# Delta rule: decayed queries, w and tail-decayed keys for one token block instead of two

### Which function is being tuned?

```python
w = t_inv @ (k_beta * jnp.exp(gc)[..., None])
q_dec = q * jnp.exp(gc)[..., None]
k_tail = k * jnp.exp(g_last[..., None] - gc)[..., None]

def step(state, inp):
    q_n, u_n, w_n, a_n, kt_n, gl_n = inp
    v_new = u_n - w_n @ state
    o_n = q_n @ state + a_n @ v_new
    state = state * jnp.exp(gl_n)[..., None, None] + jnp.swapaxes(kt_n, -1, -2) @ v_new
    return state, o_n
```

### What was edited?

`qdec`, `kbe`, `qdecT` and `wT` now hold four tiles, those of the second block; `ktail` holds four, those of the first. Each scaling on POOL is one instruction instead of two, each of the two copies on ACT one instead of two, and TensorE does four transposes and four w products per group instead of eight. The semaphores and their counts are the same.

```diff
-    kbe, qdec = eight("kbe", 0), eight("qdec", 4)
+    kbe, qdec = four_heads("kbe", 0), four_heads("qdec", 4)
-    attnT, wT = eight("attnT", 28), eight("wT", 32)
+    attnT, wT = eight("attnT", 28), four_heads("wT", 32)
-    qdecT, ktail = eight("qdecT", 36), eight("ktail", 40)
+    qdecT, ktail = four_heads("qdecT", 36), four_heads("ktail", 40)
...
-                scaled(g, 0, qdec, egc)
+                scaled(g, 0, qdec, egc, 1)
...
-                scaled(g, 2, kbe, ebeta)
-                scaled(g, 2, ktail, etail)
+                scaled(g, 2, kbe, ebeta, 1)
+                scaled(g, 2, ktail, etail, 0)
...
-                for b in range(TB):
-                    i = act.copy(qdecT[:, 4 * b:4 * b + 4, :], four(4 + b))
-                i.then_inc(sem("qdT_ready"), 1)
+                act.copy(qdecT, four(4)).then_inc(sem("qdT_ready"), 1)
...
-                        for bb in range(TB):
-                            i = act.copy(wT[:, 4 * bb:4 * bb + 4, :], four(4 + bb))
-                        i.then_inc(sem("wT_ready"), 1)
+                        act.copy(wT, four(4)).then_inc(sem("wT_ready"), 1)
...
-                for m in range(8):
-                    i = pe.transpose(bank[4 + m // 4][:, m % 4 * P:(m % 4 + 1) * P], qdec[:, m, :], ident)
+                for h in range(GH):
+                    i = pe.transpose(bank[4][:, h * P:(h + 1) * P], qdec[:, h, :], ident)
...
-                for m in range(8):
-                    i = pe.matmul(bank[4 + m // 4][:, m % 4 * P:(m % 4 + 1) * P], kbe[:, m, :], TT[:, m, :], start=True, stop=True)
+                for h in range(GH):
+                    i = pe.matmul(bank[4][:, h * P:(h + 1) * P], kbe[:, h, :], TT[:, 4 + h, :], start=True, stop=True)
```

More of the change, by code:

```diff
@@ L142, in eight, with four_heads @@
         return at(name, 8 * P, W0 + kb)[:, :].rearrange("p (n f) -> p n f", n=8)
-    kbe, qdec = eight("kbe", 0), eight("qdec", 4)
+    def four_heads(name, kb):
+        return at(name, GH * P, W0 + kb)[:, :].rearrange("p (n f) -> p n f", n=GH)
+    kbe, qdec = four_heads("kbe", 0), four_heads("qdec", 4)
     oall = [at(f"oall{n}", TB * 512, W0 + 12 + 4 * n)[:, :].rearrange("p (b d) -> p b d", b=TB) for n in range(2)]
@@ L599, in _, with scaled @@
             pool.wait_ge(sem("y_stored"), 64)
-            def scaled(g, src0, dst, fac):
-                for b in range(TB):
[L602 to L607, removed]
+            def scaled(g, src0, dst, fac, b):
+                s_ = qk[:, 4 * b + src0:4 * b + src0 + 2, :].unsqueeze(2).broadcast_to([P, 2, 2, P])
+                f_ = fac[:, b * VH + g * GH:b * VH + g * GH + GH].rearrange("p (k r) -> p k r", r=2)
+                f_ = f_.unsqueeze(3).broadcast_to([P, 2, 2, P])
+                d_ = dst.rearrange("p (k r) f -> p k r f", r=2)
+                pool.tensor_tensor(d_, s_, f_, ALU.mult).then_inc(sem("scaled"), 1)
             def even_columns(g, lv):
@@ L1976, in new_values @@
                         if b:
-                            i = pe.matmul(o_, wT[:, m, :], S[:, h, :], start=False, stop=True)
+                            i = pe.matmul(o_, wT[:, h, :], S[:, h, :], start=False, stop=True)
                     i.then_inc(sem("v_psum"), 1)
@@ L2005, in _ @@
                         if b:
-                            i = pe.matmul(o_, qdecT[:, m, :], S[:, h, :], start=False, stop=True)
+                            i = pe.matmul(o_, qdecT[:, h, :], S[:, h, :], start=False, stop=True)
                     i.then_inc(sem("o_psum"), 1)
```

### What did one profiled run look like?

One profiled execution on the slowest core, in us unless ns is written; L12 is line 12 of the kernel. 1 busy time (PEld: TensorE's weight loads), 2 busy tenths in 40 slices (PEclk: granted clock), 3 DMA queues, 4 the chain that ended last, 5 costly groups with the idle time before them and its releaser, 6 DMA issues.

```text
span 1547.4 us, 35141 instructions
## 1 busy us (share of the span) xinstructions
PE 1512.2 (98%) x15735; PEld 898.8 (58%) x15735; DVE 547.7 (35%) x763; ACT 378.0 (24%) x605; POOL 185.6 (12%) x182
## 2 busy tenths in 40 slices
PE   8999999999999998999999999999999999999997
PEld 7778888777878787733444444345344344444444
DVE  5754445576857666412111012021021011110221
ACT  5544443474646463200000000000000000000000
POOL 0100000125433425101001000000010010010000
PEclk9999999999999999999999999999999999999999
DMA  9337555543241405479999999999999999999991
GB/s 346 104 119 239 186 186 178 187 136 112 79 137 56 135 1 219 181 283 393 420 417 420 412 410 420 416 410 421 402 419 419 409 419 419 406 420 418 407 421 60
DMA packets 113099, 450.40 MB, mean 291 GB/s; under 512 B 11136, under 2 KB 42400, under 8 KB 82240
## 3 DMA queue, kind: packets, MB, share of 16 engines
q1 hardware_dynamic: 109424, 437.10, 71.9%
q0 software_dynamic: 3536, 11.14, 1.8%
HBM read 440.87 MB, written 7.34 MB: 290 GB/s over the span
## 4 chain that ended last, share of the span: by engine, by line
PE 89%; DVE 7%; ACT 1%; DMA 1%; issue 1%; POOL 1%; SPq 0%; POOLq 0%; DVEq 0%; ACTq 0%
PE banks L2050 37%; PE banks L2065 19%; PE banks L1537 8%; PE banks L1539 7%; PE banks L1538 7%; DVE cvall L1224 3%; PE banks L1966 2%; DVE wlo L1023 1%; PE banks L1956 1%; PE banks L1947 1%; DMA raw<-in_attn_w_qkv_dram 1%; PE banks L2004 1%; PE banks L1666 1%; PE banks L1975 0%; PE banks L1918 0%
## 5 line engine op out<-in xcount | busy, mean ns | idle before, releaser
L2050 PE MATMUL banks<-ring,xg 128*32 128x512 f32 (+1 forms) x6144 | 581.1, 539 | 0.0
L2050 PEld LDWEIGHTS banks<-ring,xg 128*32 128x32 f32 x6144 | 198.8, 110 | 369.8 <-issue 367.1
L2065 PE MATMUL banks<-ring,ehT 128*32 128x256 f32 x5376 | 293.0, 379 | 0.0
L1360 DVE TENSOR_TENSOR ehid<-banks,esil 64x1536 f32<-64x1536 f32 (+1 forms) x32 | 79.9, 2497 | 565.0 <-ACT esil L948 564.5
L2065 PEld LDWEIGHTS banks<-ring,ehT 128*32 128x32 f32 x5376 | 174.6, 110 | 120.0 <-issue 7.4
L948 ACT ACTIVATE esil<-banks 64x1536 f32<-64x1536 f32 (+1 forms) x32 | 39.4, 1277 | 698.1 <-PE banks L2050 698.1
L1023 DVE TENSOR_TENSOR wlo<-raw,whi 128x2048 fp32r<-128x2048 f32 x74 | 175.6, 2373 | 81.0 <-ACT whi L694 80.9
L1537 PE MATMUL banks<-whi,xhi 128*128 128x512 f32 x448 | 182.9, 408 | 4.8 <-DVE wlo L1023 2.6
L1539 PE MATMUL banks<-whi,xlo 128*128 128x512 f32 x448 | 175.7, 392 | 0.0
L1538 PE MATMUL banks<-wlo,xhi 128*128 128x512 f32 x448 | 175.3, 391 | 0.0
L694 ACT CAST whi<-raw 128x2048 fp32r<-128x2048 f32 x74 | 141.1, 1907 | 50.2 <-PE banks L1539 45.6
(11 more groups left out here) (315 smaller groups left out, 1261.4 us busy)
## 6 DMA issues: line engine op xcount, KB each, us to landing
ring<-in_moe_w_down_dram SPq DMA_DIRECT2D x112, 1024.0 KB, 11.1
ring<-in_moe_w_gate_dram SPq DMA_DIRECT2D x64, 1024.0 KB, 11.0
ring<-in_moe_w_up_dram SPq DMA_DIRECT2D x64, 1024.0 KB, 12.3
ring<-in_moe_w_gate_dram SPq DMA_DIRECT2D x64, 768.0 KB, 8.4
ring<-in_moe_w_up_dram SPq DMA_DIRECT2D x64, 768.0 KB, 10.2
raw<-in_dn_w_in_dram SPq DMA_DIRECT2D x16, 1024.0 KB, 5.0
raw<-in_ffn_w_gate_dram SPq DMA_DIRECT2D x22, 512.0 KB, 3.9
raw<-in_ffn_w_up_dram SPq DMA_DIRECT2D x22, 512.0 KB, 5.0
```

The source lines that it names most:

```text
L1360: i = dve.tensor_tensor(ehid[64 * s:64 * s + 64, 0:TILES * n_].rearrange("p (t k j) -> p t k j", t=TILES, k=k_), by_row(products, s), by_r ...
L2050: p_ = pe.matmul(bank[3 * s + t][TILE * q:TILE * (q + 1), 0:n_], xg[:, t, k, :], w[q // 2][:, s, q % 2, :], start=k == 0, stop=k == KT - 1)
L2065: i = pe.matmul(token_tile(6, t, q, 256), ehT[c][:, h_:h_ + TILE], w[:, at_:at_ + 256], start=c == 0 and m == 0 and k == 0 and t % 2 == 0, ...
```

### How long did it take before?

| what | value |
|---|---|
| median of three runs | 1546.83 us |
| the three runs | 1547.83, 1545.17, 1546.83 us |
| span of the profiled execution (the slowest run: 1547.83 us) | 1547.4 us |
| PE busy | 1512.2 us (98%) |
| VectorE (DVE) busy | 547.7 us (35%) |
| ACT busy | 378.0 us (24%) |
| POOL busy | 185.6 us (12%) |
| four head groups of the delta rule | about 330 to 625 us |
| expert stage | from 664 us to the end |

### What happened to the run time?

The edit saved 0.59% of the run time.

The median fell from 1546.83 us to 1538.07 us, by 8.76 us (five runs, 1536.89 to 1538.6 us). The ratio of the times is 0.9941, with a 95% interval from 0.993 to 0.9951. The forecast was 1542.0 us.

The account below looks back on a forecast made before the run. The prediction took TensorE to bound the kernel where the change acts. Its terms, 3.6 us of w products, 1.3 us of transposes and about 0.5 us in the last group, summed to 5.4, kept as 4.8: 1542.0 us, range 1538.0 to 1545.5.

Parts of the forecast that it names:

- The place where the change acts is bound by TensorE: Head groups ahead of the experts: TensorE busy 41.09 of 42 us in one, so work taken from it should move the end.
- The w products, 4 x 0.90 = 3.6 us: Directly behind the inverse in all four groups: halving these TensorE products saves 0.90 us each, 3.6 us in all.
- count as slack: ScalarE's two copies and GpSimd's three scalings per group halve, but hardly anyone waits for them, so no gain was counted.
- less contention: Halved ScalarE and GpSimd work might perhaps disturb VectorE less; no size was given.
- The transposes, 0.44 us in three groups and about 0.5 us more in the last: Halved query transposes on TensorE: 1.3 us over groups two to four, about 0.5 us more in the last, nothing in the first.
- 0.6 us held back because the wait for low halves might grow: TensorE's 0.9 us wait for low halves may absorb part of the saving, so 4.8 us was kept of 5.4.
- A slower end by the clock, a further 14 us at half speed: Last group: fewer filler instructions could halve the clock for about 14 us, costing 7 us, about 1549 us; slower chance 0.06.

### Why was the prediction right in direction and too small?

The forecast was 1542.0 us (range 1538.0 to 1545.5), a gain of 4.8 us; the gain was 8.76 us, to 1538.07 us. The main cause of the measured outcome is two gains. One is 3.6 us of w products that left TensorE. The other is 5.3 us ahead of the inverse, in what is called the stretch here: the time from the start of a group's key products to the first product of its inverse. Those 5.3 us hang on VectorE, which is slowed less once GpSimd scales half as much: 3.6 us come from that alone, and the rest from TensorE's halved transposes, which count only then. With GpSimd's scaling put back to eight tiles and everything else of the change kept, the kernel took 1542.70 us and the stretches were those of before to 0.02 us; with only GpSimd's scaling halved it took 1543.92 us, against 1546.6 us for the kernel before, measured beside it.

- **The place where the change acts is bound by TensorE, and what is saved ahead of the experts reaches the end.** The second half is right: the expert stage takes 883.5 us before and after. The first half is right for the w products, but not ahead of the inverse: there VectorE set the start, and four transposes fewer on TensorE did not shorten any stretch while GpSimd scaled eight tiles.
- **The w products, 4 x 0.90 = 3.6 us.** Right. The distance from the w products to the product behind them fell by 3.57 us over four groups, and with eight of them put back alone the time was 1541.68 us, 3.61 us above the change.
- **ScalarE's copies and GpSimd's scalings "count as slack".** This is the step that failed, and it failed for GpSimd. Hardly any semaphore waits for those scalings; that was read correctly and it was the wrong thing to read. Instructions of VectorE that read two SBUF tensors took longer when one of GpSimd's was under way or started with them: the masking pair 3.32 us instead of 2.34, the subtraction that makes the low halves of weights (the split) 3.19 instead of 2.28. Both stand in the row of work on VectorE that lets the inverse start. The prediction named less contention as a mere possibility and priced it at nothing; the halved scaling alone shortened the four stretches by 3.6 us. For ScalarE the step held: with eight transposes and halved scaling the stretches sum to 51.5 us with four copies per group and to 51.4 us with two.
- **The transposes, 0.44 us in three groups and about 0.5 us more in the last, none in the first where VectorE sets the pace.** The sum was about right (1.8 us forecast, 1.64 us found), but by luck. With GpSimd's scaling left at eight tiles, the halved transposes bring nothing in any group: TensorE's wait for the low halves, in the second and third group, grows from 0.9 to 1.3 us instead. With the scaling halved, TensorE sets the pace and all four groups pay, the first too (0.38 us).
- **0.6 us held back because the wait for low halves might grow.** The wrong way round: with the scaling halved that wait vanished. Those waits of 0.9 us were the sign in the profile of before that VectorE, and not TensorE, decided when the inverse started in these two groups.
- **A slower end by the clock, a further 14 us at half speed.** It did not come. The change's own profile shows the last group at full clock, no profile here has half speed for more than 6.8 us at a time within the head groups, and nothing in the timed runs points to a loss. Whether half speed has become rarer is open: the mean granted clock differs from run to run of one kernel (0.992 to 0.997 for the kernel before).

The parts do not simply add. The halved w products alone give 3.6 us, GpSimd's halved scaling alone 3.6 us, and the halved transposes without it nothing; their 1.6 us come only together with GpSimd's part. That makes 8.8 us.

How the slowing works can be read from the starts and ends. In the third group of the kernel before, GpSimd's masking of the decays E ends at 505.70 us and VectorE's masking pair T, begun at 504.00, ends at 507.32, 1.62 us later; after the change the masking ends at 499.01 and the pair at 500.63, again 1.62 us later. So the pair seems to wait until GpSimd's instruction is through. It is not undisturbed after the change either, as GpSimd's copies of A run beside it (498.96 to 501.10 us). The split shows it too: 2.28 us alone, 3.19 us when a scaling of about 1.04 us starts with it, nearly the sum. Who starts first seems to decide. In the first group of the kernel before, a split started 0.06 us ahead of a GpSimd product of 128x512 and kept its time, while GpSimd's took 3.13 us:

```profile
382.51 2.29 DVE L1023 TENSOR_TENSOR wlo<-raw,whi 128x2048 fp32r<-128x2048 f32 x1 [0.50 <-ACT whi L694]
382.57 3.13 POOL L580 TENSOR_TENSOR gm<-tabs,par 128x512 f32<-128x512 f32 x1
```

After the change the same two start together, and it is the split that takes longer:

```profile
380.06 3.18 DVE L1020 TENSOR_TENSOR wlo<-raw,whi 128x2048 fp32r<-128x2048 f32 x1 [0.56 <-ACT whi L695]
380.06 1.04 POOL L583 TENSOR_TENSOR gm<-tabs,par 128x512 f32<-128x512 f32 x1
```

The Trainium skill, on the page "SBUF — State Buffer", section "Who interferes with whom", says that a VectorE instruction with two SBUF inputs contends with a GpSimd instruction that reads SBUF, and that with at most one SBUF input, outside the 2-port modes, it does not. The traces agree: the pairs that read one PSUM bank and one SBUF tensor take 1.28 us before and after, while the masking pair and the split, with two SBUF inputs, change.

### What carries over to other kernels?

An engine for which nobody waits by semaphore can still set the pace, if its instructions slow those of another engine that is on the path; the sign is one instruction shape with different durations, such as 2.28 and 3.19 us for the same 128x2048 subtraction in one kernel. When work is taken from two engines at the same place, price each with the other's work still there and with it gone: here four transposes per group were worth nothing in the first case and 1.6 us in the second. And work whose result nobody reads can cost time even on an engine for which nobody waits: GpSimd's needless scalings alone cost 3.6 us here, by the trace.

### What had not been expected of the hardware

GpSimd suffers as VectorE does. Its scaling of 128x512 takes 1.04 us when VectorE reads a PSUM bank meanwhile, and 3.08 us when it starts beside a split that is already running. In the third group after the change:

```profile
492.82 2.93 DVE L1020 TENSOR_TENSOR wlo<-raw,whi 128x2048 fp32r<-128x2048 f32 x1
493.57 3.08 POOL L608 TENSOR_TENSOR qdec<-qk,par 128x512 f32<-128x512 f32 x1
```

The query scaling ends 0.9 us after the split, about what it takes when nothing is in its way. Halving the query scaling took off only the cheap one of its two instructions, 4.09 to 3.08 us, and still that one microsecond was enough to cut the overlap of GpSimd's masking with VectorE's masking pair from 1.70 to 0.72 us.
